# A hybrid GLA and NSA layer on eight cores: an attention order with own places for masks and exponentials, compressed values on 128 rows, and one low part made by VectorE

## What was changed

The words x and e are new in PLAN: VectorE masks item n at x n instead of at s n, and ScalarE takes the exponentials of item n at e n. The order of the other words is another one too. The compressed keys and values are stored on 128 rows (the upper ones are zero), so that their transposes and value products use all rows. VectorE makes the low part of the first block of w_cmp, after the first half of the first x_lo; GpSimd makes the other seven, and semaphore counts follow.

```diff
-    KCN = sb("cmp_keys", [64, NKV, 2, DH], F32, RWK + 42 * KB)
+    KCN = sb("cmp_keys", [P, NKV, 2, DH], F32, RWK + 42 * KB)
...
-    VC = sm("cmp_values", [64, NKV, 2 * DH], F32R)
+    VC = sm("cmp_values", [P, NKV, 2 * DH], F32R)
...
-    PLAN = """s0 s1 gla_v s2 s3 i0 hidden level_q state cmp_out state_end u0 u1 cmp_turn z_turn u2 v0 s4 u3 v1
-        s5 l0 u4 v2 s6 l1 u5 s7 v3 l2 u6 v4 i1 i2 u7 v5 l3 s8 u8 v6 s9 l4 u9 v7 s10 l5 u10 v8 s11 l6 u11 v9 i3
-        l7 u12 v10 u13 v11 gla_out s12 s13 gla_gate u14 v12 s14 u15 v13 gla_turn s15 i4 i5 u16 v14 u17 v15 m0
-        u18 v16 m1 u19 v17 m2 u20 v18 m3 u21 v19 m4 u22 v20 m5 u23 v21 m6 u24 v22 m7 u25 v23 m8 u26 v24 m9
-        u27 v25"""
+    PLAN = """s0 x0 e0 s1 x1 e1 gla_v s2 x2 e2 s3 x3 e3 i0 hidden level_q state cmp_out u0 state_end cmp_turn u1 z_turn
+        u2 s4 l0 x4 v0 x5 u3 s5 v1 u4 l1 e4 v2 s6 v3 x6 e5 u5 l2 s7 u6 x7 e6 v4 s8 v5 l3 v6 i1 x8 i2 e7 u7
+        l4 x9 s9 e8 u8 s10 e9 x10 l5 v7 u9 u10 s11 l6 e10 v8 x11 u11 l7 e11 i3 u12 x12 v9 s12 gla_out v10
+        u13 e12 x13 s13 v11 gla_gate v12 u14 u15 x14 s14 v13 e13 x15 s15 gla_turn u16 u17 v14 v15 i4 e14
+        m0 u18 m1 i5 e15 v16 u19 v17 m2 u20 v18 m3 u21 v19 m4 u22 v20 m5 u23 v21 m6 u24 v22 m7 u25 v23 m8
+        u26 v24 m9 u27 v25"""
...
     def compressed_kT(x):
-        return x.rearrange("p (h a c) -> p h a c", h=NKV, a=2)
+        return x.rearrange("p (h z) -> p h z", h=NKV)[:, :, 0:64].rearrange("p h (a c) -> p h a c", a=2)
...
             for kv in range(NKV):
-                mm = pe.transpose(cmp_bank()[:, kv * 64:kv * 64 + 64], KCN[:, kv].rearrange("p r d -> p (r d)"),
-                                  ident[0:64, 0:64])
+                mm = pe.transpose(cmp_bank()[:, kv * P:kv * P + P], KCN[:, kv].rearrange("p r d -> p (r d)"), ident)
...
-            pe.matmul(out, v, PTh[0:w, u % PRING], start=first, stop=False)
-            pe.matmul(out, v, PTl[0:w, u % PRING], start=False, stop=last).then_inc(s_pv, 1)
+            pe.matmul(out, v, PTh[:, u % PRING], start=first, stop=False)
+            pe.matmul(out, v, PTl[:, u % PRING], start=False, stop=last).then_inc(s_pv, 1)
...
         for kind, n in order:
-            if kind == "s":
-                if late:
-                    exponents()
-                late.append(n)
+            if kind == "e":
+                exponents(n)
             elif kind == "u":
                 tile_hi(n)
-                if late:
-                    exponents()
...
         for k in range(KD):
-            if k < 2:
-                pool.wait_ge(s_whi_first, k + 1)
+            if k == 1:
+                pool.wait_ge(s_whi_first, 2)
                 pool.tensor_tensor(WCl[:, k], WCr[:, k], WCh[:, k].bitcast(F32), ALU.subtract).then_inc(s_wlo, 1)
...
                     dve.scalar_tensor_tensor(XTl[:, k, cols], XR[:, k, cols], gpre[:, k:k + 1],
                                              XTh[:, k, cols].bitcast(F32), ALU.mult, ALU.subtract).then_inc(s_xlo, 1)
+                    if k == 0 and half == 0:
+                        dve.wait_ge(s_whi_first, 1)
+                        dve.tensor_tensor(WCl[:, 0], WCr[:, 0], WCh[:, 0].bitcast(F32), ALU.subtract).then_inc(s_xlo, 1)
...
         for kind, n in order:
-            if kind == "s":
+            if kind == "x":
                 mask_max(n)
```

More of the change, by code:

```diff
@@ L345, in build_program @@
     s_xhi = sem("x_hi_made")
-    s_xlo = sem("x_lo_made")
+    s_xlo = sem("x_lo_and_first_w_cmp_lo_made")
     s_whi = sem("w_hi_made")
@@ L720, in _ @@
                     cmp_half(k, half, WCh, XTh, k == 0, False)
-                pe.wait_ge(s_xlo, 2 * k + half + 1)
+                pe.wait_ge(s_xlo, 1 if k + half == 0 else 2 * k + half + 2)
                 cmp_half(k, half, WCh, XTl, False, False)
-                if half == 0:
-                    pe.wait_ge(s_wlo, 2 * k + 1)
+                if k == 0:
+                    pe.wait_ge(s_xlo, 2)
+                elif half == 0:
+                    pe.wait_ge(s_wlo, 2)
                 cmp_half(k, half, WCl, XTh, False, False)
@@ L728, in _ @@
             slc_pair(k, XTl, WSh, False, False)
-            pe.wait_ge(s_wlo, 2 * k + 2)
+            pe.wait_ge(s_wlo, 2 * k + 1)
             slc_pair(k, XTh, WSl, False, False)
@@ L736, in _ @@
             slc_pair(k, XTh, WSh, False, False)
-            pe.wait_ge(s_xlo, k + 3)
+            pe.wait_ge(s_xlo, k + 4)
             for half in range(2):
@@ L740, in _ @@
             slc_pair(k, XTl, WSh, False, False)
-            pe.wait_ge(s_wlo, k + 3)
+            pe.wait_ge(s_wlo, k + 2)
             for half in range(2):
@@ L1051, in values @@
             kv, br = steps[s]
-            w = min(P, width(s))
             first, last = u in (unit0[0], unit0[3]), u + 1 in (unit0[3], unit0[6])
@@ L1356, in compressed_hi @@
             act.wait_ge(s_ktr, len(K_STAGES) + 1)
-            act.activation(KTJ[:, :, 0, :, WHALF:], compressed_kT(cmp_bank()[:, 0:P]), ACT.Copy).then_inc(s_khi, 1)
+            act.activation(KTJ[:, :, 0, :, WHALF:], compressed_kT(cmp_bank()[:, 0:2 * P]), ACT.Copy).then_inc(s_khi, 1)
         def take_gate():
@@ L1401, in gate_hi, with exponents @@
             act.activation(PGh[k][:], PG[k][:], ACT.Copy).then_inc(s_pgh, 1)
-        late = []
-        def exponents():
-            for n in maxima(late.pop()):
+        def exponents(item):
+            for n in maxima(item):
                 exponent(n)
@@ L1426, in _ @@
                     gate_hi(n - len(units) + GATES_EARLY)
-            elif kind == "i" and late:
-                exponents()
             elif kind in stages:
-                if late:
-                    exponents()
                 stages[kind]()
@@ L1471, in _ @@
         for k in range(KD):
-            if k < 2:
-                pool.wait_ge(s_whi_first, k + 1)
+            if k == 1:
+                pool.wait_ge(s_whi_first, 2)
                 pool.tensor_tensor(WCl[:, k], WCr[:, k], WCh[:, k].bitcast(F32), ALU.subtract).then_inc(s_wlo, 1)
-                pool.wait_ge(s_whi, k + 1)
-            else:
-                pool.wait_ge(s_whi, k + 1)
+            pool.wait_ge(s_whi, k + 1)
+            if k > 1:
                 pool.tensor_tensor(WCl[:, k], WCr[:, k], WCh[:, k].bitcast(F32), ALU.subtract)
@@ L1875, in compressed_lo @@
             dve.wait_ge(s_khi, len(K_STAGES) + 1)
-            dve.tensor_tensor(KTJ[:, :, 1, :, WHALF:], compressed_kT(cmp_bank()[:, 0:P]),
+            dve.tensor_tensor(KTJ[:, :, 1, :, WHALF:], compressed_kT(cmp_bank()[:, 0:2 * P]),
                               KTJ[:, :, 0, :, WHALF:].bitcast(F32), ALU.subtract).then_inc(s_klo, 1)
```

## The computation

```python
xn = rms_norm(h, pre_norm)
proj = xn @ w_in
...
kc = rope_partial(compress(k_cmp, ...), cmp_end)      # 63 compressed keys
vc = compress(v_cmp, ...)                             # 63 compressed values
...
s = einsum('bqhgd,bihd->bhgqi', qblk, kc)
p_cmp = softmax(where(valid, s, -1e30)) * valid
o_cmp = einsum('bhgqi,bihd->bqhgd', p_cmp, vc)
p_slc = softmax(where(m, q @ k_selected, -1e30))
o_slc = p_slc @ v_selected
p_win = softmax(where(mw, q @ k_window, -1e30))
o_win = p_win @ v_window
o = g[..., 0:1] * o_cmp + g[..., 1:2] * o_slc + g[..., 2:3] * o_win
mixed = concat([o_gla, o_nsa * silu(n_z)]) @ w_out
```

## Baseline

| what | before |
|---|---|
| median of 3 runs | 252.9 us (252.27 to 254.57) |
| the profiled execution's own time | 252.47 us |
| span of its slowest core (core 6) | 250.6 us |
| span of the other cores | 247.8 to 249.2 us |
| granted TensorE clock, core 6 | 0.986 |
| TensorE matmuls busy | 238.9 us, 95% |
| VectorE busy | 155.8 us, 62% |
| ScalarE busy | 149.1 us, 60% |
| GpSimd busy | 90.5 us, 36% |
| TensorE's share of the chain that ended last | 76% |

### Profiler output for the unedited kernel

How to read it: one execution, slowest core, us unless ns; L and a number is a source line. 1 busy time by engine, 2 the same in 40 slices (tenths; PEclk the granted TensorE clock), 3 DMA queues, 4 the chain that set the end, 5 groups by cost and what they waited for, 6 DMA issues and landing times.

```text
span 250.6 us, 3699 instructions; the slowest of 8 cores (247.8 to 250.6 us)
## 1 busy us (share of the span) xinstructions
PE 238.9 (95%) x1371; PEld 198.8 (79%) x1371; DVE 155.8 (62%) x306; ACT 149.1 (60%) x265; POOL 90.5 (36%) x88
## 2 busy tenths in 40 slices
PE   6899999999999999999999999999999979999990
PEld 4788889999988788888999948988888856644790
DVE  1545303456981998838692884768897773567343
ACT  3676476936459786544883367217766874882431
POOL 1667420694000000000233033995174793760300
PEclk9799999999999999999999999999999999999997
DMA  5999999992007327363709942097992698000002
GB/s 151 276 327 293 271 311 304 268 291 75 0 10 250 102 86 212 91 199 144 305 17 277 360 188 84 5 188 227 248 330 67 199 284 322 3 0 1 3 0 84
DMA packets 17638, 42.94 MB, mean 171 GB/s; under 512 B 1954, under 2 KB 6868, under 8 KB 17492
## 3 DMA queue, kind: packets, MB, share of 16 engines
q1 hardware_dynamic: 17476, 42.70, 55.8%
q10 hardware_dynamic: 144, 0.00, 0.0%
HBM read 42.17 MB, written 0.52 MB: 170 GB/s over the span
## 4 chain that ended last, share of the span: by engine, by line
PE 76%; issue 8%; ACT 5%; DVE 4%; POOL 3%; DMA 2%; DVEq 0%; POOLq 0%
PE psum L695 9%; PE psum L684 6%; PE psum L683 6%; PE psum L682 6%; PE psum L1045 4%; PE psum L703 3%; PE psum L1076 3%; PE psum L937 3%; PE psum L953 3%; PE psum L888 3%; PE psum L871 3%; PE psum L890 3%; PE psum L889 3%; PE psum L835 2%; PE psum L837 2%
## 5 line engine op out<-in xcount | busy, mean ns | idle before, releaser
L1384 ACT ACTIVATE pT_hi<-psum 128x512 fp32r<-128x512 f32 (+1 forms) x28 | 16.5, 594 | 16.0 <-PE psum L1045 15.9
L1949 DVE TENSOR_TENSOR pT_lo<-psum,pT_hi 128x512 fp32r<-128x512 f32 (+1 forms) x28 | 19.2, 690 | 9.4 <-ACT pT_hi L1384 9.2
L1502 POOL TENSOR_TENSOR gla_gate<-gla_gate,gla_gain 128x512 f32<-128x512 f32 x1 | 1.3, 1304 | 60.9 <-DVE gla_gate L1794 60.9
L682 PE MATMUL psum<-w_gla_win_hi,xT_hi 128*128 128x512 f32 (+1 forms) x64 | 22.4, 351 | 0.0
L683 PE MATMUL psum<-w_gla_win_lo,xT_hi 128*128 128x512 f32 (+1 forms) x64 | 22.4, 350 | 0.0
L684 PE MATMUL psum<-w_gla_win_hi,xT_lo 128*128 128x512 f32 (+1 forms) x64 | 22.4, 350 | 0.0
L1741 DVE TENSOR_TENSOR w_own_lo<-w_own,w_own_hi 128x792 fp32r<-128x792 f32 (+1 forms) x16 | 18.1, 1162 | 2.6 <-ACT w_own_hi L1256 2.6
L1527 POOL TENSOR_TENSOR p_slc<-p_slc,gate_over_sum 128x512 f32<-128x512 f32 x16 | 17.0, 1094 | 0.3
L1256 ACT ACTIVATE w_own_hi<-w_own 128x792 fp32r<-128x792 f32 (+1 forms) x16 | 14.8, 957 | 3.5 <-DMA w_own<-in_w_own 3.2
L888 PE MATMUL psum<-gla_k_dec_hi,x_tok_hi 128*128 128x256 f32 x56 | 16.3, 290 | 0.0
L890 PE MATMUL psum<-gla_k_dec_hi,x_tok_lo 128*128 128x256 f32 x56 | 15.8, 283 | 0.0
(11 more groups left out here) (295 smaller groups left out, 718.2 us busy)
## 6 DMA issues: line engine op xcount, KB each, us to landing
x_rows<-in_x_tok SPq DMA_DIRECT2D x8, 512.0 KB, 8.7
w_own<-in_w_own SPq DMA_DIRECT2D x8, 512.0 KB, 4.9
w_out<-in_w_out SPq DMA_DIRECT2D x8, 512.0 KB, 7.6
w_gate<-in_ple_gate SPq DMA_DIRECT2D x8, 512.0 KB, 10.9
x_tok<-in_x_tok SPq DMA_DIRECT2D x7, 512.0 KB, 5.1
w_own<-in_w_own SPq DMA_DIRECT2D x8, 396.0 KB, 3.9
x_raw<-in_xT SPq DMA_DIRECT2D x6, 512.0 KB, 7.1
w_gla_win_raw<-in_w_gla_win SPq DMA_DIRECT2D x8, 256.0 KB, 6.4
```

What stands on the lines that cost most here:

```text
L682: pe.matmul(out, XTh[:, k, ts], wh[:, k, 0:hi], start=first, stop=False)
L1949: dve.tensor_tensor(PTl[0:w, u % PRING], bank(4 + u % 2)[0:w], PTh[0:w, u % PRING].bitcast(F32), ALU.subtract).then_inc(s_plo, 1)
```

## Measured

The edit saved 1.4% of the run time.

The kernel after takes 249.17 us (median of 4 runs, 248.79 to 249.41), the kernel before 252.59 us beside it (median of 4). The ratio is 0.9863, with a 95% interval of 0.9826 to 0.9900: it is 1.4% faster, 3.4 us. The forecast was 251.1 us in a range of 248.8 to 253.4.

What follows compares the result with a forecast made beforehand. TensorE, busy 95% of the span, was taken as the bound, with only gaps between its matmuls to win. Gains of 1.2 + 0.2 + 0.3 + 0.1 = 1.8 us, allowing for new waits, led to 251.1 us, 80% range 248.8 to 253.4.

Steps and rivals of the forecast that it cites:

- faster by over 1%: Outcome for the whole kernel's time, given a chance of 0.35.
- within 1%: Outcome for the whole kernel's time, given a chance of 0.55.
- TensorE bounds the kernel and only gaps can be won: Where the change acts: TensorE is busy 95% of the span, its work nearly the same afterwards; only gaps between matmuls count.
- The 1.26 us gap ahead of the second key head's first value product: TensorE's wait for ScalarE's GLA output copy, queued behind exponentials; moving those of items 14 and 15 gives about 1.2 us.
- The window transposes win 0.2 us: The 0.36 us gap ahead of the first window transposes, ending on GpSimd's scaling, may close or move: 0.2 us.
- Full rows give 0.15 us at each of two places: Compressed value products on 128 rows instead of 64 should give back about 0.15 us at two places: 0.3 us.
- At the start the first x_lo half ends 0.1 us sooner: Without GpSimd's overlapping 0.73 us subtraction, VectorE's first x_lo half may end 0.1 us sooner.
- The sum of 1.8 us: All expected gains together: 1.2 + 0.2 + 0.3 + 0.1 us.
- Slower, at 254.7 us: Item 15's later exponentials delay VectorE's low tiles and GpSimd's scaling; TensorE stalls 3 us. Slower by over 1%: chance 0.10.

## Afterwards

### Why the prediction was right in direction and short in size

The forecast was 251.1 us, the kernel took 249.17 us, 0.4 us above the lower end of the range; of the three outcomes, "faster by over 1%", which came, had been given less (0.35) than "within 1%" (0.55). The main cause of the 3.4 us is the new order with own places for masks and exponentials: put alone into the kernel before, it shortened the stretches from the first score product to the last transposed tile by 2.93 of the 3.37 us lost on a median core, and the kernel took 248.25 us against 251.73 us. Its largest single part is the place of two items' exponentials and of the inverses behind them, at the start of the second key head: those moved alone, with TensorE's order as before, took 1.73 us off these stretches and brought the kernel from 252.02 to 250.06 us.

- *TensorE bounds the kernel and only gaps can be won*: right in the main. Matmuls stayed at 1371 and the busy share at 95%. But not every gap showed as idle time: up to the first output product 1.82 of the 2.85 us won were idle before, and the rest stood as busy time, in matmuls whose starts lay further apart than they do now.
- *The 1.26 us gap ahead of the second key head's first value product gives 1.2 us, since the exponentials of items 14 and 15 now follow ScalarE's copy of the GLA output (mix_T) and reordered TensorE words fill the time*: the queue was the right reason, the size too small, and the filling wasn't needed. With TensorE's order untouched the places of both items gave 1.39 us up to the first output product and another 0.34 us behind it, where the low parts of tiles 16 and 17 no longer come late. Where item 15 goes mattered as much as item 14: with item 14 alone moved behind mix_T the gap closed (1.40 us less), but 2.4 us of exponentials then stood ahead of tile 16, the next stretch grew by 1.27 us, and the kernel stayed at its time (ratio 0.9991).
- *The window transposes win 0.2 us*: right. They start 0.54 us behind the start of the last score product, 0.76 before; the wait shrank by 0.22 us, and 0.14 us of it are left.
- *Full rows give 0.15 us at each of two places*: the right cause, about half the size. The lengths compared, 0.49 us on 64 rows and 0.50 us on 128, came from different places, the latter right behind a wait; in the same place a 128-row product takes 0.39 us. In the new order 64 rows made the steps at the first place 0.28 us dearer, and at the second place, behind the last tile, the starts lie 0.38 us closer with full rows, in the old order and in the new one. How much of it was kept hung on what came next. With full rows alone in the old order the first place's gain went into the mix_T wait, 1.37 instead of 1.26 us, and the kernel stayed at its time (ratio 1.0001); behind the second place the wait of the last output products for VectorE took back 0.20 us in both orders. The Trainium skill's page "TensorEngine Tiling (Array Packing)", section Tiling Modes, says that a change of the tiling mode drains the engine. The trace agrees as far as a delay goes, with three starts around the 64-row products each 0.09 or 0.10 us later than with 128 rows; the compressed tile's transposes, on 128 rows and 64 columns, show none (0.36 us to the next start, as after full ones).
- *At the start the first x_lo half ends 0.1 us sooner*: it did, and by more. It took 0.75 us on every core, against 0.98 to 1.28 us on seven of the eight before, and on the median core TensorE took it up 0.96 us behind its first products instead of 1.33 us. None of it arrived: the first score product starts at 140.85 us on the mean of the cores before and at 141.23 after, within a scatter of 3 us between cores.
- *The sum of 1.8 us*: this is the step that failed, by 1.6 us. It was mis-sized in its largest terms. The mix_T gap with what hung on it was worth 1.73, not 1.2 us. And the rest of the order, priced at the window gap's 0.2 us alone, was worth 1.20 us (75.88 us for both stretches with the two items' places, 74.68 us with the whole new order). The full rows make up the other 0.44 us of 3.37, instead of 0.3; VectorE's low part lies ahead of all of this, where nothing was won. Of the 1.20 us the traces show three pieces: the window's 0.22 us; 0.35 us ahead of the GLA's last level (before it started 0.73 us behind a product of 0.23 us, now 0.51 us behind transposes of 0.36 us); and about 0.48 us between the start of the state product's second half, with the transposes of the first tile, and the end of the first value product (6.94 us before; 7.56 us after, with 1.10 us of scores and a GLA level in between that stood elsewhere). The last 0.15 us weren't located. TensorE's waits before listed 0.3 us ahead of the GLA's last level and 0.2 us ahead of an early tile; both were left unpriced.
- *Slower, at 254.7 us, if the late inverses hold up VectorE's low tiles and GpSimd's window scaling, and TensorE behind them, from tile 20 on*: the delay came, the stall didn't. VectorE waited 0.69 us for item 15's exponentials ahead of the low part of tile 18, but that part ended at 204.38 us, and the transposes of tile 20, which need it, start at 205.05 us; GpSimd's window scaling began at 204.16 us, and the first window tile is transposed at 208.57 us. So there was slack of 0.67 us for the one and over 3 us for the other. A late inverse can hold TensorE elsewhere: with the new queues under TensorE's old order the window scaling of the first key head held TensorE for 2.0 us, one of several waits of a kernel that took 254.19 us.

### What to carry to other kernels

An in-order queue serves many consumers: ask of each long operation in it which short copy stands behind it, and move it behind all the copies that the bounding engine needs soon, not behind the first one only; a copy let through one step earlier just hands the wait to the next. A better place and a better order belong together: the new order under the old rule for masks and exponentials lost 3.6%, the new queues under the old order 1.2%, both together won 1.2%, all against the kernel before. And price a small saving ahead of a wait on another engine as zero until that wait is gone.

### What the runs showed of the hardware that was not expected

A pair of products on 64 rows is dear at its edges: placed between 128-row products, the starts around it lie 0.25, 0.33 and 0.32 us apart instead of 0.16, 0.23 and 0.23 with 128 rows. In the same place the first of the pair takes 0.49 us by the profile, on 128 rows 0.39 us, and the second 0.39 us either way.

On VectorE the first x_lo half, with two operands in SBUF, took 0.98 to 1.28 us on the seven cores of the kernel before where GpSimd's subtraction had begun or began with it, and 0.75 us on each of the eight cores without that subtraction. On all seven it ended 0.55 us behind the end of the subtraction, whenever it had begun. On the eighth core it began 0.06 us ahead, kept its 0.75 us, and the subtraction took 1.28 us instead of 0.73. The Trainium skill's page "SBUF — State Buffer", section "SBUF: two separate sides", says that a VectorE operation with two SBUF inputs and a GpSimd operation that reads SBUF share a port pair, which the one that starts first holds for its whole instruction; the trace agrees on all eight cores, as far as starts 0.01 us apart on one of them tell which was first.
